# Rows of the second layer norm loaded two experts later, the ninth weight place filled early, fillers on TensorE before the first expert

## The diff under test

SyncE no longer loads the rows of the second norm (eight DMAs of 64 KB) ahead of the tenth half; it does so behind the sixteenth (`k == 15`). The load of the ninth place is issued behind the fourth half instead of behind the eighth. VectorE does the second gain pass of `acc` behind the first tokens' scale and shift instead of ahead of it. TensorE gets 5 more fillers before the members of the experts are known, 3, 2 and 5 new ones in later waits, and its wait for the block counts moves from ahead of the selection to ahead of the loop over the experts.

```diff
                     elif k < HALVES:
-                        sp.wait_ge(rowmax, HEADS)
-                        sp.wait_ge(o_filled, PAIRS)
+                        continue
                     else:
                         before_e, before_j = divmod(k - HALVES, EXPERT_HALVES)
                         if k == HALVES:
-                            sp.wait_ge(gained, TILES)
-                            for which, row in enumerate((ln2_g, ln2_b)):
-                                for q in range(QUARTERS):
-                                    sp.dma_start(ln2_rows[q * BLOCK:(q + 1) * BLOCK, which, :],
-                                                 row[:, q * QD:(q + 1) * QD].broadcast_to([BLOCK, QD])).then_inc(ln2_landed, 16)
                             sp.wait_ge(blocks_ready, 1)
...
                     expert_half(e, j)
+                    if k == 3:
+                        sp.wait_ge(rowmax, HEADS)
+                        sp.wait_ge(o_filled, PAIRS)
+                        expert_half(*divmod(2 * SLOTS, EXPERT_HALVES))
+                    if k == HALVES + EXPERT_HALVES:
+                        sp.wait_ge(gained, TILES)
+                        for which, row in enumerate((ln2_g, ln2_b)):
+                            for q in range(QUARTERS):
+                                sp.dma_start(ln2_rows[q * BLOCK:(q + 1) * BLOCK, which, :],
+                                             row[:, q * QD:(q + 1) * QD].broadcast_to([BLOCK, QD])).then_inc(ln2_landed, 16)
...
             dve.wait_ge(rows_landed, 16 * 5)
-            for t in range(TILES):
+            def gain_rows_of(t):
                 dve.wait_ge(zhat_ready, 2 * t + 2)
                 v.scalar_tensor_tensor(out=acc[:, t, :], in0=acc[:, t, :], scalar=small[:, 32 + 2 * t:33 + 2 * t], in1=ln_g_row,
                                        op0=ALU.subtract, op1=ALU.mult).then_inc(gained, 1)
+
+            gain_rows_of(0)
...
             take_xe(1, 1)
+            gain_rows_of(1)
...
-            keep_clock(3, 12)
+            keep_clock(3, 17)
             pe.wait_ge(members, 1)
...
             p.matmul(ps[0:EXPERTS, 6, 0:1], mem[:, 1, :], ones[:, 0:1], start=False, stop=True).then_inc(ranks, 1)
+            keep_clock(3, 3)
             pe.wait_ge(block_cnt, 1)
...
-            pe.wait_ge(blocks_ready, 1)
             pe.wait_ge(fold_ready, 1)
             pe.wait_ge(zhat_ready, 2 * TILES)
...
             select()
+            keep_clock(3, 2)
             pe.wait_ge(xg_ready, 1)
             turn_selected()
+            keep_clock(3, 5)
...
+            pe.wait_ge(blocks_ready, 1)
             for e in range(EXPERTS - 1):
```

## The computation

```python
proj = x @ w_in                       # q, k, v of two groups of heads
oa = chunked_relbias_attention(...)   # 16 heads
ob = sliding_gqa_sinks(...)           # 16 heads
mixed = concat([rms_norm(oa, gain_a), rms_norm(ob, gain_b)])
x = layer_norm(ALPHA * x + mixed @ w_out, ln1_g, ln1_b)
# HierMoE: best of 4 groups, then the best 2 of its 8 experts, weighted by gate
for e in 32 experts:
    h = silu(x @ w_gate[e]) * (x @ w_up[e])      # 2048 -> 512
    y += (h * gate[:, e]) @ w_down[e]            # 512 -> 2048
out = layer_norm(ALPHA * x + y, ln2_g, ln2_b)
```

## Baseline

| what | value |
|---|---|
| median of 3 runs | 1312.53 us |
| profiled execution | 1312.98 us, span 1311.3 us |
| TensorE busy | 1092.1 us (83%) |
| VectorE busy | 581.1 us (44%) |
| ScalarE busy | 311.8 us (24%) |
| weight queue (q1) | 464.42 MB, 86.4% of the 16 DMA engines |
| mean granted clock of TensorE | 0.918 |
| chain that ended last | DMA 48%, TensorE 48% |

### Its profile

The page is one execution under the profiler, slowest core; times in us unless marked ns, Lnnn a source line. Parts: engine busy times, 40 slices in busy tenths (PEclk is TensorE's granted clock), DMA queues, the critical chain, the costliest instruction groups (busy, mean ns, idle before and its releaser), DMA issues.

```text
span 1311.3 us, 21523 instructions
## 1 busy us (share of the span) xinstructions
PE 1092.1 (83%) x8236; PEld 600.2 (46%) x8236; DVE 581.1 (44%) x820; ACT 311.8 (24%) x529; POOL 168.0 (13%) x391
## 2 busy tenths in 40 slices
PE   9999999999989776679877976797677776768986
PEld 8998889778844222223322432242222322223442
DVE  6544555665365243224433543252233424224565
ACT  5433476884151000001100100110000000001122
POOL 3000023331021010001100111010000101000110
PEclk9999999999989799888987999898888879888998
DMA  9755554547789999999999999999999999998796
GB/s 348 213 190 193 178 167 164 195 144 268 314 358 427 428 427 428 427 429 427 427 427 428 427 427 428 428 426 430 425 428 428 427 428 427 428 426 360 318 426 286
DMA packets 64299, 471.43 MB, mean 360 GB/s; under 512 B 9445, under 2 KB 9541, under 8 KB 39265
## 3 DMA queue, kind: packets, MB, share of 16 engines
q1 hardware_dynamic: 62432, 464.42, 86.4%
q0 software_dynamic: 1232, 4.31, 0.9%
q10 hardware_dynamic: 560, 1.59, 0.4%
HBM read 467.78 MB, written 2.41 MB: 359 GB/s over the span
## 4 chain that ended last, share of the span: by engine, by line
DMA 48%; PE 48%; ACT 2%; DVE 2%; issue 1%; ACTq 0%; POOL 0%; DVEq 0%; POOLq 0%
DMA ring<-in_w_up 29%; DMA ring<-in_w_gate 18%; PE ps L1640 10%; PE ps L1343 8%; PE ps L1345 7%; PE ps L1344 7%; PE ps L1651 4%; PE ps L1600 2%; PE ps L1630 2%; PE ps L1623 1%; PE ps L1388 1%; PE ps L1396 1%; PE ps L1606 1%; PE ps L1414 1%; PE ps L1506 0%
## 5 line engine op out<-in xcount | busy, mean ns | idle before, releaser
L1640 PE MATMUL ps<-ring,reg_q 128*32 128x512 f32 x2144 | 320.5, 734 | 176.5 <-DMA ring<-in_w_up 88.2
L1640 PEld LDWEIGHTS ps<-ring,reg_q 128*32 128x32 f32 x2144 | 76.8, 122 | 400.6 <-issue 241.0
L1212 DVE COPY reg_q<-ps 128x512 f32<-128x512 f32 x36 | 38.0, 1055 | 470.8 <-PE ps L1640 470.8
L978 DVE TENSOR_TENSOR ring_r<-ring,ring_r 128x2048 fp32r<-128x2048 f32 x50 | 114.8, 2309 | 40.8 <-ACT ring_r L764 40.5
L1343 PE MATMUL ps<-reg_t_r,ring_r 128*128 128x256 f32 x416 | 120.7, 290 | 0.8 <-DVE ring_r L1050 0.6
L1344 PE MATMUL ps<-reg_x_r,ring_r 128*128 128x256 f32 x416 | 117.5, 283 | 0.0
L1345 PE MATMUL ps<-reg_t_r,ring_r 128*128 128x256 f32 x416 | 117.5, 283 | 0.0
L1651 PE MATMUL ps<-ring,work 128*32 128x512 f32 x1008 | 115.8, 595 | 1.1
L764 ACT CAST ring_r<-ring 128x2048 fp32r<-128x2048 f32 x50 | 94.2, 1902 | 28.3 <-DMA ring<-in_w_in 28.3
L682 POOL COPY pick_gate<-work 128x2 f32 x36 | 6.7, 187 | 695.4 <-PE ps L1686 693.8
L906 ACT COPY reg_q<-ps 128x512 f32<-128x512 f32 x36 | 37.7, 1048 | 215.6 <-PE ps L1640 215.6
(11 more groups left out here) (272 smaller groups left out, 1409.9 us busy)
## 6 DMA issues: line engine op xcount, KB each, us to landing
ring<-in_w_gate SPq DMA_DIRECT2D x64, 2048.0 KB, 37.3
ring<-in_w_down SPq DMA_DIRECT2D x54, 2048.0 KB, 40.5
ring<-in_w_up SPq DMA_DIRECT2D x53, 2048.0 KB, 40.3
ring<-in_w_in SPq DMA_DIRECT2D x35, 1024.0 KB, 5.2
reg_v<-in_w_up SPq DMA_DIRECT2D x11, 2048.0 KB, 40.2
reg_v<-in_w_down SPq DMA_DIRECT2D x10, 2048.0 KB, 41.9
ring<-in_w_out SPq DMA_DIRECT2D x16, 1024.0 KB, 5.1
reg_v<-ext_dram POOLq DMA_DIRECT2D x8, 512.0 KB, 6.2
```

Of the source, the lines that this page charges most:

```text
L978: v.tensor_tensor(lo_part(i), raw_part(i), hi_part(i).bitcast(f32), ALU.subtract).then_inc(part_split, 1)
L1212: v.tensor_copy(gu_turned[:, 1], ps[:, 1, :].rearrange("p (m c) -> p m c", c=FC)).then_inc(up_sb, 1)
L1640: ins = p.matmul(ps[q * BLOCK:(q + 1) * BLOCK, m, :], xeT[:, 2 * h + c, q * BLOCK:(q + 1) * BLOCK], w[:, c * 4 + q, :], start=h == 0 and c ...
```

## Forecast, written ahead of the run

From 383 us on the stream of expert weights was taken to bound the kernel (DMA share 1.00 to 1.01). Its start 3.3 us earlier, less 1.5 us for the rows, net 1.8 us, gave 1310.7 us, range 1308.9 to 1313.6.

## Timing with the edit

About level: a run takes 0.27% more time than it did.

| | before | after |
|---|---|---|
| first comparison, medians of 9 and 9 | 1313.48 us | 1317.98 us (1313.88 to 1318.62) |
| ratio, 95% interval | | 1.0027 [1.0018, 1.0035] |
| second comparison, medians of 29 and 11 | 1314.41 us | 1316.46 us (1314.19 to 1318.59) |
| ratio, 95% interval | | 1.0014 [1.0005, 1.0024] |
| profiled execution (span) | 1312.98 us (1311.3) | 1313.88 us (1312.2) |

The kernel is slower, by 4.5 us in the first comparison and 2.0 us in the second. The profiled execution is the quickest of its nine; it shows the mechanism, not the median. The two profiled executions lie only 0.9 us apart.

A forecast was written before the change was run, and what follows sets the result against it.

The forecast's parts named there:

- That the stream sets the end, and the first half product its start: From 383 us on: expert weights bound the kernel; the tenth half, issued at 380.57 after the first half gate product, starts them.
- That filling the ninth place early brings nothing alone: Hole of 353 to 360: 4.9 us of transfer goes early, but the queue runs dry about 371 instead of 376.
- That the clock would hold and the start come 3.3 us earlier: Before the tenth half: selection 0.8 us, transposes 0.65, first half product about 3.4 to 1.7, dropped wait 0.2; sum 3.3.
- That the rows cost 1.2 to 1.8 us, taken as 1.5: Second norm's rows in the full stream: 0.52 MB cost 1.2 us at 427 GB/s, up to 1.8 at 163 GB/s.
- The other side I named: Clock falls, five fillers behind the transposes hold the product back 0.8 us: about 1314.8 us; slower by over 0.2%, chance 0.11.

## Looking back

### Why the prediction was wrong

I forecast 1310.7 us (1308.9 to 1313.6): the start of the weight stream 3.3 us earlier, less 1.5 us for loading the second norm's rows inside the stream. What starts the stream is the load of the tenth half expert; the fillers are matmuls whose result nobody reads, put into TensorE's waits to hold its clock. The kernel took 1317.98 us against 1313.48, and 1316.46 against 1314.41 when measured again.

**The main cause is the load of the second norm's rows inside the full weight stream, which costs 3.6 to 4.2 us and not 1.5.** With those loads cut to one partition each the changed kernel took 1312.65 us instead of 1316.46. With nothing but those loads moved in the kernel before, that took 1318.59 us instead of 1314.41 (interval 2.9 to 6.3 us more). In eight traces the time from the issue of the tenth half to the last product that waits for the unbroken stream (some 123 us ahead of the end) is 807.7 to 808.3 us without full rows in the stream and 811.3 to 811.9 with them, whatever else was changed.

- *That the stream sets the end, and the first half product its start:* right up to that last product. The tail from there on took 121.4 to 125.1 us, as the clock went. The interval above is the same to 0.6 us within each group, whether the tenth half was issued at 377.3 or 381.0.
- *That filling the ninth place early brings nothing alone:* the trace agrees. The DMA share from 353 to 360 rose from 0.01 to 0.57, and from 374 to 377 it fell from 0.88 to 0.00, with the queue waiting for the first product. It was not run alone. The interval above is 811.6 us with the ninth place filled early and 811.3 without.
- *That the clock would hold and the start come 3.3 us earlier:* right in the profiled execution (clock 1.00 from 370 to 383; issue at 377.33 instead of 380.57, 3.2 us), and wrong as a difference of the two kernels. I took the loss of clock in one trace of the kernel before for its state in every execution. A kernel with the old twelve fillers also kept the clock at 1.00 and issued the tenth half at 377.34. In the kernel before with the rows moved it was 379.80: there the clock was 1.00 up to 377, and the first product, at 376.57, waited for the two gain passes of VectorE (4.59 us). With the second pass moved and the clock held the first product began at 375.35 to 376.08, and at 375.36 also without the new fillers. So 0.5 to 1.2 us of the earlier start come from the order of the passes and not from the clock; the forecast had said that they would come to stand in the way. Leaving all fifteen new fillers out of the changed kernel gave 1316.58 us against 1316.46. With the rows' loads cut to one partition each the whole rest of the change was worth 1.8 us with the new fillers (1312.65 against 1314.41) and 0.2 us without them (1313.46 against 1313.62). So by medians this term was between nothing and 1.8 us (the intervals reach to 2.6), and not 3.3. By traces it looks like more: three of the four without the new fillers had a low clock between 370 and 383, and none of the four with them. The two do not agree, and why is open. The same code of the first tail product took 1.92 us in one trace of the changed kernel and 3.40 in the other. The Trainium skill, "TensorE: Matmul & The Clock Gate", Part 1, says that the gate's activity monitor runs free of the kernel's start, so that one kernel meets a different number of slow matmuls from run to run. The two traces agree.
- *That the rows cost 1.2 to 1.8 us, taken as 1.5:* this is the step that failed. I took the upper bound, 1.8 us, from the rate in the idle queue (163 GB/s at a share of 0.57), which prices the rows' own packets there. It leaves out that they get slower themselves in a full queue, and what they do to their neighbours. In the full queue the rate fell to 269 and 313 GB/s for 8 us at a share of 1.03 and 0.99; the bytes not moved make 2.5 us and the rows' own 1.2. From the packet records of the two traces: the 256 packets of 2 KB took 109 ns each in the idle queue and 141 in the full one (256 x 141 ns over 16 engines is 2.3 us), and the 57 packets of 16 KB that started among them took 991 ns instead of 617 (57 x 374 ns over 16 is 1.3 us). That is 3.6 us together. Loads of the same shape from 256 different rows left the same hole (310 and 272 GB/s) and 1315.86 us, so reading one row again and again is not it. Whether it is the small packets or the 32 partitions that each load goes to, no run separates. The Trainium skill, "DMA: Bandwidth & Descriptors", section "Bandwidth", warns that transfers under 64 KB are dominated by their descriptors. These loads of 64 KB lie just at that limit. The same section of the Trainium skill gives 0.95 us for one of 64 KB into 128 partitions issued from GpSimd, so that eight, one after the other, would be 7.6 us, an estimate from that page. The runs here show about half of that, 3.6 to 4.2 us for the eight loads together, issued from SyncE; the measurement decides.
- *The other side I named* (clock fallen, fillers holding the product back, 1314.8 us) was not seen in a trace: in all four with the fifteen fillers the clock was 1.00 from 370 to 383. A smaller form of it was: in the second trace of the changed kernel the clock was 0.50 from 364 to 367, the fillers there took 5.67 us, and the tenth half was issued at 378.07 and not 377.33.

With both terms as measured the sum is 3.6 to 4.2 us lost and 0 to 1.8 gained: 1.8 to 4.2 us slower. The second comparison, 2.0 us, lies in that; the first, 4.5 us, a little above, with an interval of 2.4 to 4.6 us. What makes that remainder is open, and so is what the fillers are worth in the median: executions of one kernel lie 3 to 7 us apart (those of the changed kernel from 1313.88 to 1318.62). The traces show a part of that spread. Two products in the tail took 1.92 or 3.3 to 3.6 us, and 3.64 or 5.1 to 5.3 us, by the clock of the moment (in the changed kernel 1.00 from 1188 to 1190 with the short one, 0.50 from 1283 to 1286 with the long one), and the rest of the span was 121.4 us where both were short and 124.8 to 125.1 where both were long. No trace fell on an execution of the changed kernel near 1318 us.

### What to carry to other kernels

In a stage bound by DMA, price a load by what it does to the queue when it is full, not by its bytes and not by its time in an idle queue: here 0.52 MB in packets of 2 KB displaced 3.6 to 4.2 us, three times its bytes. A hole in the stream is the place for such loads, even where they seem to stand in the way. Before a clock that fell in one trace is counted as a gain to be had, look at a second trace of the same code: where the fall depends on the execution, fillers can be worth only a part of it (here at most 1.8 of 3.3 us by medians).

### What was unexpected of the hardware

- Large packets in flight beside small ones get slower themselves: 16 KB in 991 ns instead of 617 while 2 KB packets pass, with the queue at a share of 1.0. The other four traces with full rows in the stream have 1029 to 1059 ns.
- The time from a given issue to the last product of an unbroken stream of 800 us repeats within 0.6 us from kernel to kernel (811.3 to 811.9 us in five traces), while the whole time varies by 4 us. The interval settles what medians of ten executions leave open.
- Fillers run at the clock of the moment too. With the clock at 0.50 from 364 to 367 in one execution of the changed kernel, seventeen of them took 5.67 us, and the first routing product behind them began at 369.11 instead of 368.26.
